# A decoder layer with product-key experts: a third early expert chunk beside each ranking head, and its low half from GpSimd

## The chip, the cores and the metric

One Trainium2 chip, one of its cores. The metric is the device time of one execution in microseconds; less is better. Engines: TensorE (PE; PEld is its weight loads), VectorE (DVE), ScalarE (ACT), GpSimd (POOL), SyncE (SP, which only issues transfers here).

## What is computed

One layer of a decoder over 1024 tokens of width 1024 in float32: attention of two kinds, an output projection, then a mixer that retrieves single-neuron experts by product keys, and a final norm. The change touches the mixer:

```python
def peer(hn, w_pq, sub_keys, u_emb, v_emb):
    q = (t @ w_pq).reshape(-1, PEER_HEADS, 2, PEER_QDIM // 2).astype(jnp.float32)
    sc = jnp.einsum('thpc,hpnc->thpn', q, sub_keys.astype(jnp.float32))
    vals, idx = lax.top_k(sc, PEER_TOPK)
...
    best, flat = lax.top_k(cand.reshape(cand.shape[0], PEER_HEADS, PEER_TOPK * PEER_TOPK), PEER_TOPK)
...
    gate = jax.nn.softmax(best, axis=-1)
...
        act = jax.nn.gelu(jnp.einsum('td,thkd->thk', tc, u_sel).astype(jnp.float32), approximate=False)
        return jnp.einsum('thk,thkd->td', (act * gc).astype(tc.dtype), v_emb[ec])
```

There are 8 heads, 128 keys in each half, so 16384 experts, and 16 experts per token and head.

## The kernel before

The program runs in stages: input projection, attention, output projection (to about 757 us), ranking (`route`), spreading of the gates (`spread_gates`), experts (`run_experts`). Float32 products are made of three products of a 32-bit type of TensorE that keeps fewer bits: high half times high half, high times low, low times high. A tensor x is split by a copy on ScalarE into x_hi and a subtraction x - x_hi into x_lo.

**Experts.** Of the 1024 tokens the first 384 gather their experts' rows one by one; GpSimd fetches a row per token with an indirect DMA, VectorE makes the dot products with u (`dot`), and TensorE the sums over v (`sums`, 128x512, from group 17 on). For the other 640 tokens all 16384 experts are computed densely, in 128 chunks of 128 experts, two chunks (c = 0 and 1) to a group g, 64 groups. A chunk's `activations` are 48 products of 128x320 (two banks of 320 tokens, 24 terms each); Gelu on ScalarE and a product with the gates on VectorE (`gated`) give w, split into w_hi and w_lo. Then `out` makes 60 products of 128x512 per group, and VectorE adds ten results to the output. TensorE's order in group g is: activations of chunk (g+1, 0); row sums; half of `out`; activations of (g+1, 1); row sums; the other half of `out`. `out(g)` waits for v_hi and v_lo of both chunks of g (lines 1842 and 1843). v_hi is made by `copy_v` on ScalarE, which waits until the previous group's last product is done, as v_hi has one buffer per chunk; `split_v` on VectorE follows.

**Early chunks.** Sixteen of the 128 chunks have their activations made ahead, beside the ranking, where TensorE has time: chunks 3, 11, 19, ... (`PRE_STEP`, `PRE_AT`, lines 42 and 43; `place(n)` tells whether chunk n is one). Their activations after Gelu go to DRAM (`scr_act`) and come back into `early`; `activations`, `copy_u`, `gelu`, `split_u` return at once for them.

**Ranking.** Per head: TensorE turns the keys (`turn_keys`), makes the queries for both halves z (`queries`, 96 products of 128x512), and the scores (`scores`, 8 products for each z into one pair of banks). ScalarE copies queries and scores out (lines 1200 and 1213), and splits the next head's weights (w_hi, line 1208). VectorE ranks the scores of z = 0 (`best16`), subtracts w_lo for the next head (line 1415), ranks z = 1, then the pairs; GpSimd sums and multiplies key numbers (line 1306). The order on each engine is written out by hand; heads 2 to 7 carry two early chunks each, one between the two halves' queries and one behind the scores, and four follow the last head. In `early(k)` TensorE first makes the low half of u itself: identity times u_raw minus identity times u_hi, into banks 3 and 7, from which ScalarE copies it (`copy_low`, line 1177). Then come the 48 products of line 1100 into banks 6 and 7. Loops run over pairs of heads on SP, TensorE, ScalarE, GpSimd and VectorE.

Of the kernel before, what the change touches and what calls it, by code (L numbers as in the profile page):

```python
# [41 lines left out]
PRE = 16  # L42
PRE_STEP, PRE_AT = 8, 3
# [934 lines left out]
def route(core, hn_hi, hn_lo, w_raw, keys, slotT, eid, eidT, sgate):  # L978
# [15 lines left out]
    with ExitStack() as ctx:  # L994
# [19 lines left out]
        u_hi, u_lo = sb("u_hi_r", [P, D], f32r), sb("u_lo_r", [P, D], f32r)  # L1014
        minus = sb("minus_ident", [P, P], f32r)
# [32 lines left out]
        def _(sp):  # L1048
            w_v = core.i["w_pq"].rearrange("l (k p) n -> p (l k) n", p=P)
            k_v = core.i["sub_keys"].rearrange("l h z n c -> n (l h) z c")  # L1050
            def load_u(it, b, m):
                sp.wait_ge(low_done, ONE + it * 8 + (b * 2 + m - 4) * 2)
                sp.dma_start(u_raw[:, :], core.i["uT"][bass.ds(it * (4 * PRE_STEP) + (b * 2 + m - 4) * PRE_STEP + PRE_AT, 1), :, :]
                             .rearrange("o p d -> p (o d)")).then_inc(u_in, 16)
# [12 lines left out]
            with sp.Fori(0, NH2 - 1) as it:  # L1067
                for b in range(2):
                    load_head(it + 1, b)
                    load_u(it + 1, b, 0)  # L1070
                    load_u(it + 1, b, 1)
            for b in range(2):
                load_u(NH2, b, 0)
                load_u(NH2, b, 1)
# [5 lines left out]
        def _(pe):  # L1080
            def early(k):
                pe.wait_ge(u_hi_ready, ONE + k + 1)
                for part, bank in ((0, 3), (1, 7)):
                    if part:
                        pe.wait_ge(gelu_ready, ONE + k)
                    else:
                        pe.wait_ge(u_lo_ready, ONE + k * 2)
                    cs = slice(part * BANK, (part + 1) * BANK)
                    nc.tensor.matmul(ps[:, bank, :], core.ident[:, :], u_raw[:, cs], start=True, stop=False)
                    nc.tensor.matmul(ps[:, bank, :], minus[:, :], u_hi[:, cs], start=False, stop=True  # L1090
                                     ).then_inc(low_done, 1)
                for a in range(ACT_BANKS):
                    ts = slice(T0 + a * ACT_COLS, T0 + (a + 1) * ACT_COLS)
                    if a:
# [1132 lines left out]
```

## Time and profile before

| | us |
|---|---|
| median of 3 runs (3358.42 to 3367.15) | 3360.82 |
| profiled execution, its own time | 3365.18 |
| its span | 3363.4 |
| PE busy | 3103.4 (92%) |
| PEld busy | 2420.4 (72%) |
| DVE busy | 2200.9 (65%) |
| ACT busy | 1032.4 (31%) |
| POOL busy | 988.1 (29%) |

Busy time is the sum of an engine's instructions as the profiler took them; consecutive products overlap, so a TensorE that is always busy may still be waiting a little. Differences of start times tell a stretch's length more surely than durations. In the rows, brackets hold the idle time in front of an instruction and what ended it.

### The profile page before, as it was taken

How to read it: one execution, taken by the hardware profiler on the slowest of the kernel's cores; microseconds unless marked ns; L12 is line 12 of the kernel's file. 1: busy time of each engine (PE TensorE's matmuls, PEld its weight loads, DVE VectorE, ACT ScalarE, POOL GpSimd, SP SyncE). 2: the span in 40 equal slices, each digit the busy share in tenths (PEclk: the TensorE clock that was granted, in tenths of full speed). 3: DMA queues.
4: the chain of work that ended last, by engine and by line, in shares of the span. 5: the costliest groups of instructions: out<-in, count | busy, mean ns of one | idle time of the engine just before them, and what ended most of it. 6: DMA issues, size and time to landing. Idle time of an engine off the chain costs nothing.

```text
span 3363.4 us, 47386 instructions
## 1 busy us (share of the span) xinstructions
PE 3103.4 (92%) x17533; PEld 2420.4 (72%) x17533; DVE 2200.9 (65%) x5368; ACT 1032.4 (31%) x1477; POOL 988.1 (29%) x944
## 2 busy tenths in 40 slices
PE   8997999987999866689999999999999999999997
PEld 4444666546787656688988888788778788778785
DVE  2213544336898889958888878777777777454544
ACT  2224655212323279822222222222112221222221
POOL 0000000001222300023333456656556665232322
PEclk9998999998999899999999999999999999999998
DMA  5213010102111125798777799999999999676665
GB/s 191 93 66 125 27 51 26 46 13 98 62 66 51 45 76 165 243 310 284 269 265 260 268 365 376 375 359 371 347 373 371 378 364 350 247 262 220 241 219 199
DMA packets 307046, 715.96 MB, mean 213 GB/s; under 512 B 23952, under 2 KB 141968, under 8 KB 305424
## 3 DMA queue, kind: packets, MB, share of 16 engines
q0 software_dynamic: 110736, 403.23, 32.7%
q1 hardware_dynamic: 173696, 291.54, 24.4%
q10 hardware_dynamic: 22400, 18.37, 1.7%
q8 instruction: 131, 2.15, 0.3%
q14 instruction: 83, 0.68, 0.1%
HBM read 633.88 MB, written 75.50 MB: 211 GB/s over the span
## 4 chain that ended last, share of the span: by engine, by line
PE 53%; DVE 9%; DMA 1%; issue 1%; ACT 0%; POOL 0%; POOLq 0%; ACTq 0%; DVEq 0%; SPq 0%
PE psum L1850 25%; PE psum L1834 23%; PE psum L1877 5%; DVE first L1556 5%; DVE one L1549 1%; DVE second L1559 1%; DVE res L2026 1%; DVE res L2011 0%; DMA rows<-scr_rows 0%; DVE u_lo L1979 0%; DMA v_ring<-v_rows,eidT 0%; DVE w_lo L1996 0%; DVE v_lo L2001 0%; DMA scr_g<-gates 0%; POOL v_ring L1818 0%
## 5 line engine op out<-in xcount | busy, mean ns | idle before, releaser
L1818 POOL DMA_INDIRECT v_ring<-v_rows,eidT x384 | 444.5, 1158 | 623.7 <-PE psum L1877 515.1
L1834 PE MATMUL psum<-hn_hi_e,u_hi 128*128 128x320 f32 x1792 | 557.4, 311 | 10.4 <-PEq L103 5.0
L1834 PE MATMUL psum<-hn_lo_e,u_hi 128*128 128x320 f32 x1792 | 556.6, 311 | 0.0
L1834 PE MATMUL psum<-hn_hi_e,u_lo 128*128 128x320 f32 x1792 | 555.7, 310 | 0.0
L1850 PE MATMUL psum<-v_hi,w_hi 128*128 128x512 f32 x1280 | 513.3, 401 | 19.3 <-DVE coefT L2038 8.9
L2011 DVE TENSOR_TENSOR res<-psum,res 128x512 f32<-128x512 f32 x640 | 433.2, 688 | 130.7 <-PE psum L1850 130.3
L1850 PE MATMUL psum<-v_hi,w_lo 128*128 128x512 f32 x1280 | 503.1, 393 | 0.0
L1850 PE MATMUL psum<-v_lo,w_hi 128*128 128x512 f32 x1280 | 502.8, 393 | 0.0
L1811 POOL DMA_INDIRECT res<-u_rows,eid x288 | 334.9, 1163 | 299.3 <-DVE dots L2026 238.6
L2026 DVE CUSTOM_DVE_ANT_0 res<-res,rows 128x1024 f32<-128x1024 f32 x288 | 350.5, 1222 | 56.0 <-DMA res<-u_rows,eid 45.1
L1918 ACT ACTIVATE psum<-psum 128x640 f32<-128x640 f32 x112 | 77.1, 688 | 941.5 <-PE psum L1834 941.5
L1834 PEld LDWEIGHTS psum<-hn_hi_e,u_hi 128*128 128x128 f32 x1792 | 338.9, 189 | 15.7 <-issue 11.4
L1850 PEld LDWEIGHTS psum<-v_hi,w_hi 128*128 128x128 f32 x1280 | 242.3, 189 | 146.1 <-issue 80.1
L1834 PEld LDWEIGHTS psum<-hn_lo_e,u_hi 128*128 128x128 f32 x1792 | 338.9, 189 | 4.5
L1834 PEld LDWEIGHTS psum<-hn_hi_e,u_lo 128*128 128x128 f32 x1792 | 338.8, 189 | 0.0
L1991 DVE TENSOR_TENSOR w<-psum,w 128x640 f32<-128x640 f32 x112 | 92.3, 824 | 350.0 <-ACT psum L1918 334.6
L1850 PEld LDWEIGHTS psum<-v_hi,w_lo 128*128 128x128 f32 x1280 | 242.4, 189 | 51.8
L1850 PEld LDWEIGHTS psum<-v_lo,w_hi 128*128 128x128 f32 x1280 | 242.5, 189 | 47.1
L1574 PE MATMUL psum<-second,first 128*128 128x128 f32 x1280 | 163.5, 282 | 78.8 <-DVE second L1559 78.2
L1929 ACT ACTIVATE v_hi<-v_raw 128x1024 fp32r<-128x1024 f32 x128 | 128.4, 1051 | 327.6 <-PE psum L1850 327.6
L1574 PEld LDWEIGHTS psum<-second,first 128*128 128x128 f32 x1280 | 150.8, 194 | 91.6 <-DVE first L1556 91.6
L468 PE MATMUL psum<-w_in,hT 128*128 128x512 f32 (+1 forms) x512 | 211.6, 575 | 0.0
(237 smaller groups left out, 4542.9 us busy)
## 6 DMA issues: line engine op xcount, KB each, us to landing
v_raw<-v_rows SPq DMA_DIRECT2D x128, 512.0 KB, 6.8
u_raw<-uT SPq DMA_DIRECT2D x112, 512.0 KB, 6.6
w<-scr_g SPq DMA_DIRECT2D x128, 320.0 KB, 4.6
scr_g<-gates SPq DMA_DIRECT2D x4, 8192.0 KB, 30.9
scr_m<-st_m SPq DMA_DIRECT2D x8, 1024.0 KB, 4.0
w_raw<-in_w_pq SPq DMA_DIRECT2D x8, 1024.0 KB, 6.5
u_raw_r<-uT SPq DMA_DIRECT2D x16, 512.0 KB, 3.6
scr_g<-gates ACTq DMA_DIRECT2D x1, 7680.0 KB, 37.9
```

The lines of the kernel that those rows point to most:

```text
L468: last = nc.tensor.matmul(ps[:, 2 + c, 0:width(c)], hT[:, k, j, :], w_in[:, j, c * BANK:c * BANK + width(c)], start=j == 0, stop=j == KD - 1)
L1556: nc.vector.tensor_scalar(first[:, b, t, :], iota_f[:, :], flat[:, 0, at:at + 1], flat[:, 2, at:at + 1], ALU.is_equal, ALU.mult).then_inc( ...
L1574: last = nc.tensor.matmul(slot, first[:, b, t, :], second[:, b, t, :], start=True, stop=True)
L1811: pool.indirect_dma_start(u_slot(n % U_RING), None, core.i["u_rows"], bass.IndirectOffsetOnAxis(eid[:, n // P, n % P:n % P + 1], 0)).then_ ...
L1818: pool.indirect_dma_start(v_ring[:, m % V_RING, :], None, core.i["v_rows"], bass.IndirectOffsetOnAxis(eidT[:, m // P, t:t + 1], 0)).then_i ...
L1834: last = nc.tensor.matmul(ps[:, a, 0:COLS], x[:, c, j, :], y[:, j, a * COLS:(a + 1) * COLS], start=m == 0, stop=m == len(terms) - 1)
L1850: last = nc.tensor.matmul(ps[:, OUT_AT + F % OUT_BANKS, :], x[:, b, c, i * P:(i + 1) * P], y[:, c, half * BANK:(half + 1) * BANK], start=m ...
L1877: last = nc.tensor.matmul(ps[k * QUAD:(k + 1) * QUAD, SUM_AT + half, :], strip[:, p % 2, at:at + QUAD], v_ring[:, n % V_RING, half * BANK: ...
L1929: nc.scalar.activation(v_hi[:, c, :], v_raw[:, c, :], ACT.Copy).then_inc(v_hi_ready, 1)
L1991: nc.vector.tensor_tensor(half, ps[:, 0:ACTS, 0:COLS], half, ALU.mult).then_inc(w_ready, 1)
L2011: nc.vector.tensor_tensor(r, ps[:, OUT_AT + F % OUT_BANKS, :], r, ALU.add).then_inc(added, 1)
L2026: nc.vector.tensor_tensor_reduce(out=x, in0=x, in1=rows[:, :], scale=1.0, scalar=0.0, op0=ALU.mult, op1=ALU.add, accum_out=dots[:, tile % ...
```

## The change

- 22 early chunks in place of 16: three in each of heads 2 to 7, four behind. They are chunks 3, 8, 13, ..., 108, a step of 5 in place of 8.
- In a head the first stays between the two halves' queries, the second comes behind the second queries and ahead of the scores, the third behind the scores.
- The low half of u is subtracted on GpSimd from u_raw and u_hi (`low`), two of them at the start of a head's work and one in its midst. The identity products and ScalarE's copies of the low half go, and the negative identity.
- On ScalarE a copy of u and a Gelu follow each half's queries, ahead of w_hi and the score copies.
- SP loads three chunks of u per head, each when the subtraction of the last is done. Loops over heads on ScalarE and GpSimd are written out.

```diff
-PRE = 16
-PRE_STEP, PRE_AT = 8, 3
+PER_HEAD, U_BUFS = 3, 1
+PRE = 6 * PER_HEAD + 4
+PRE_STEP, PRE_AT = 5, 3
...
-            def load_u(it, b, m):
-                sp.wait_ge(low_done, ONE + it * 8 + (b * 2 + m - 4) * 2)
+            def load_u(k):
+                sp.wait_ge(u_lo_ready, ONE + k)
...
-            def early(k):
+            def early(k, r):
                 pe.wait_ge(u_hi_ready, ONE + k + 1)
-                for part, bank in ((0, 3), (1, 7)):
...
-                    nc.tensor.matmul(ps[:, bank, :], core.ident[:, :], u_raw[:, cs], start=True, stop=False)
-                    nc.tensor.matmul(ps[:, bank, :], minus[:, :], u_hi[:, cs], start=False, stop=True
-                                     ).then_inc(low_done, 1)
+                pe.wait_ge(gelu_ready, ONE + k)
...
             def head(it, b, chunks=True):
...
                 turn_keys(it, b)
                 queries(it, b, 0)
-                if chunks:
-                    early(it * 4 + b * 2 - 4)
+                chunk(0)
                 queries(it, b, 1)
+                chunk(1)
                 scores(it, b, 0)
                 scores(it, b, 1)
-                if chunks:
-                    early(it * 4 + b * 2 - 3)
+                chunk(2)
...
+            def copy_u(k):
+                act.wait_ge(u_in, ONE + k * 16 + 16)
+                if k >= U_BUFS:
+                    act.wait_ge(act_done, ONE + k + 1 - U_BUFS)
+                nc.scalar.activation(u_hi[:, k % U_BUFS, :], u_raw[:, :], ACT.Copy).then_inc(u_hi_ready, 1)
...
-                    if z == 0 and chunks:
-                        copy_low(h - 2, 0)
-                        gelu(h - 2, 0)
-                        copy_u(h - 2, 1)
-                if split_next:
+                    if chunks:
+                        copy_u(k + 1 + z)
+                        gelu(k + z)
+                if h + 1 < PH:
                     act.wait_ge(w_pq_in, ONE + h * 16 + 32)
                     nc.scalar.activation(w_hi[:, :, :], w_raw[:, :, :], ACT.Copy).then_inc(hi_made, 1)
...
                 if chunks:
-                    copy_low(h - 2, 1)
-                    gelu(h - 2, 1)
+                    gelu(k + 2)
                 exponentials(h)
...
+            copy_u(k)
+            copy_u(k + 1)
+            gelu(k)
+            gelu(k + 1)
             exponentials(PH)
+            copy_u(k + 2)
+            copy_u(k + 3)
+            gelu(k + 2)
+            gelu(k + 3)
...
+            def low(k):
+                pool.wait_ge(u_hi_ready, ONE + k + 1)
+                if k >= U_BUFS:
+                    pool.wait_ge(act_done, ONE + k + 1 - U_BUFS)
+                nc.gpsimd.tensor_tensor(u_lo[:, k % U_BUFS, :], u_raw[:, :], u_hi[:, k % U_BUFS, :].bitcast(f32), ALU.subtract
+                                        ).then_inc(u_lo_ready, 1)
+
+            for h in range(PH):
+                k = (h - 1) * PER_HEAD
+                if h:
+                    low(k)
+                    low(k + 1)
+                pool.wait_ge(keys_ranked, ONE + h + 1)
...
+                    if q == 0 and h:
+                        low(k + 2)
+                if h == PH - 1:
+                    low(k + 3)
```

How this moves instructions, at three places. First TensorE around the scores of a head with early chunks, before (line 1121 queries, 1130 scores, 1089 and 1090 identity products of the chunk behind them):

```order
L1121 MATMUL psum<-hn_hi,w_hi 128x512 x8
L1121 MATMUL psum<-hn_lo,w_hi 128x512 x8
L1121 MATMUL psum<-hn_hi,w_lo 128x512 x8
L1128 REGISTER_ALU
L1130 MATMUL psum<-keysT,peer_qT 128x128 x8
L1127 REGISTER_ALU
L1128 REGISTER_ALU
L1130 MATMUL psum<-keysT,peer_qT 128x128 x8
L1082 REGISTER_ALU
L1087 ISA
L1089 MATMUL psum<-u_raw_r,ident 128x512
L1090 MATMUL psum<-u_hi_r,minus_ident 128x512
```

and of the change (1109 queries, 1089 products of an early chunk, 1118 scores):

```order
L1109 MATMUL psum<-hn_hi,w_hi 128x512 x8
L1109 MATMUL psum<-hn_lo,w_hi 128x512 x8
L1109 MATMUL psum<-hn_hi,w_lo 128x512 x8
L1081 REGISTER_ALU
L1089 MATMUL psum<-hn_hi,u_hi_r 128x320 x8
L1089 MATMUL psum<-hn_lo,u_hi_r 128x320 x8
L1089 MATMUL psum<-hn_hi,u_lo_r 128x320 x8
L1089 MATMUL psum<-hn_hi,u_hi_r 128x320 x8
L1089 MATMUL psum<-hn_lo,u_hi_r 128x320 x8
L1089 MATMUL psum<-hn_hi,u_lo_r 128x320 x8
L1116 ISA
L1118 MATMUL psum<-keysT,peer_qT 128x128 x8
```

The 48 products of a chunk have come between the last queries and the scores.

Next ScalarE between the second half's queries and the scores, before (1200 query copies, 1208 w_hi, 1213 score copies):

```order
L1200 ACTIVATE peer_qT<-psum 128x512
L1199 REGISTER_ALU
L1200 ACTIVATE peer_qT<-psum 128x512
L1207 ISA
L1208 ACTIVATE w_hi<-w_raw 128x2048
L1210 REGISTER_ALU
L1213 ACTIVATE sc<-psum 128x1024
L1210 REGISTER_ALU
L1213 ACTIVATE sc<-psum 128x1024
```

and of the change (1187, 1194, 1198 are the same three; 1164 is the copy of u, 1170 the Gelu, 1173 its store):

```order
L1187 ACTIVATE peer_qT<-psum 128x512 x2
L1164 ACTIVATE u_hi_r<-u_raw_r 128x1024
L1170 ACTIVATE slotT<-psum 128x640
L1173 DMA scr_act<-slotT 128x640
L1194 ACTIVATE w_hi<-w_raw 128x2048
L1198 ACTIVATE sc<-psum 128x1024 x2
```

A copy of u and a Gelu with its store stand ahead of w_hi and the score copies.

Last TensorE at the start of group 18 of the experts stage, before (1834 activations, 1877 row sums, 1850 `out`):

```order
L1834 MATMUL psum<-hn_hi_e,u_hi 128x320
L1834 MATMUL psum<-hn_lo_e,u_hi 128x320
L1834 MATMUL psum<-hn_hi_e,u_lo 128x320
L1877 MATMUL psum<-v_ring,strip 32x512 x8
L1850 MATMUL psum<-v_hi,w_hi 128x512
L1850 MATMUL psum<-v_lo,w_hi 128x512
L1850 MATMUL psum<-v_hi,w_lo 128x512
```

and of the change (1844 `out`, 1871 row sums):

```order
L1844 MATMUL psum<-v_hi,w_hi 128x512
L1844 MATMUL psum<-v_lo,w_hi 128x512
L1844 MATMUL psum<-v_hi,w_lo 128x512
L1871 MATMUL psum<-v_ring,strip 32x512 x8
L1844 MATMUL psum<-v_hi,w_hi 128x512
L1844 MATMUL psum<-v_lo,w_hi 128x512
L1844 MATMUL psum<-v_hi,w_lo 128x512
```

Chunk (19, 0) is number 38, an early one, so the products that stood at the group's start are gone, and `out` of the last group, the row sums and `out` of this group follow one another.

## Rows read from the trace of the kernel before

**Rows 1.** Busy time: us, PE, PEld, DVE, ACT, POOL, granted clock, DMA share, GB/s.
```profile
944.00:992.00 48.00, 44.82 (x239) 38.17 (x238) 43.34 (x232) 14.84 (x19) 13.02 (x21) 1.00 0.18 60
...
1700.00:3363.00 1663.00, 1623.59 (x9358) 1328.74 (x9356) 1136.41 (x1634) 357.71 (x434) 782.29 (x691) 0.99 0.83 311
```

**Rows 2.** Timeline of TensorE, a ranking head: start, us, instruction, [idle before, its releaser].
```profile
942.47 1.02 PE L1089 MATMUL psum<-u_raw_r,ident 128*128 128x512 f32 x2
...
944.65 1.33 PE L1100 MATMUL psum<-hn_hi,u_hi_r 128*128 128x320 f32 x8
...
951.69 2.03 PE L1121 MATMUL psum<-hn_hi,w_hi 128*128 128x512 f32 x8
...
962.89 1.95 PE L1130 MATMUL psum<-keysT,peer_qT 128*128 128x128 f32 x16
...
966.45 2.05 PE L1130 MATMUL psum<-keysT,peer_qT 128*128 128x128 f32 x16 [1.61 <-ACT sc L1213]
...
979.50 2.12 PE L1121 MATMUL psum<-hn_hi,w_hi 128*128 128x512 f32 x8 [1.57 <-DVE w_lo L1415]
```

**Rows 3.** Timeline of ScalarE, the same head and the next one's first score copy.
```profile
953.25 0.70 ACT L1183 ACTIVATE slotT<-psum 128x640 f32<-128x640 f32 x1
...
954.63 1.06 ACT L1172 ACTIVATE u_hi_r<-u_raw_r 128x1024 fp32r<-128x1024 f32 x1 [0.68 <-ACT slotT L1183]
...
963.58 1.90 ACT L1208 ACTIVATE w_hi<-w_raw 128x2048 fp32r<-128x2048 f32 x1
...
965.38 1.02 ACT L1213 ACTIVATE sc<-psum 128x1024 f32<-128x1024 f32 x1
...
1013.71 1.02 ACT L1213 ACTIVATE sc<-psum 128x1024 f32<-128x1024 f32 x1
```

**Rows 4.** Timeline of VectorE, the same head: w_lo for the next head.
```profile
976.98 2.29 DVE L1415 TENSOR_TENSOR w_lo<-w_raw,w_hi 128x2048 fp32r<-128x2048 f32 x1 [0.57 <-DVE top_u L1333]
```

**Rows 5.** Timeline of GpSimd: the same product in two places of a head.
```profile
986.55 2.95 POOL L1306 TENSOR_TENSOR found<-hit,number 128x1600 f32<-128x1600 bf16 x1
...
1012.44 3.69 POOL L1306 TENSOR_TENSOR found<-hit,number 128x1600 f32<-128x1600 bf16 x1
```

**Rows 6.** TensorE at the last early chunk, and the busy time of that stretch.
```profile
1168.33 1.93 PE L1089 MATMUL psum<-u_raw_r,ident 128*128 128x512 f32 x2 [2.32 <-ACT u_hi_r L1172]
...
1172.30 1.33 PE L1100 MATMUL psum<-hn_hi,u_hi_r 128*128 128x320 f32 x8
...
1168.00:1172.00 4.00, 3.67 (x6) 1.71 (x6) 3.86 (x11) 0.88 (x2) 0.00 (x0) 0.57 0.12 46
```

**Rows 7.** Timeline of ScalarE, late experts stage: the start of three groups.
```profile
2467.39 2.01 ACT L1929 ACTIVATE v_hi<-v_raw 128x1024 fp32r<-128x1024 f32 x2 [6.56 <-PE psum L1850]
...
2499.24 2.01 ACT L1929 ACTIVATE v_hi<-v_raw 128x1024 fp32r<-128x1024 f32 x2 [6.55 <-PE psum L1850]
...
2524.07 2.01 ACT L1929 ACTIVATE v_hi<-v_raw 128x1024 fp32r<-128x1024 f32 x2 [3.65 <-PE psum L1850]
```

**Rows 8.** ScalarE, VectorE, TensorE at an early group's start (1641), then a late one's (2435).
```profile
1641.33 2.01 ACT L1929 ACTIVATE v_hi<-v_raw 128x1024 fp32r<-128x1024 f32 x2 [4.49 <-PE psum L1850]
...
1645.63 2.35 DVE L2001 TENSOR_TENSOR v_lo<-v_raw,v_hi 128x1024 fp32r<-128x1024 f32 x2
...
2435.55 2.01 ACT L1929 ACTIVATE v_hi<-v_raw 128x1024 fp32r<-128x1024 f32 x2 [6.55 <-PE psum L1850]
...
2437.24 2.36 DVE L2001 TENSOR_TENSOR v_lo<-v_raw,v_hi 128x1024 fp32r<-128x1024 f32 x2
...
2442.42 1.92 PE L1877 MATMUL psum<-v_ring,strip 128*32 128x512 f32 x16
```

**Rows 9.** Timeline of ScalarE, first experts groups: three more group starts.
```profile
1561.38 2.01 ACT L1929 ACTIVATE v_hi<-v_raw 128x1024 fp32r<-128x1024 f32 x2 [4.49 <-PE psum L1850]
...
1584.60 2.01 ACT L1929 ACTIVATE v_hi<-v_raw 128x1024 fp32r<-128x1024 f32 x2 [3.51 <-PE psum L1850]
...
1613.39 2.01 ACT L1929 ACTIVATE v_hi<-v_raw 128x1024 fp32r<-128x1024 f32 x2 [4.49 <-PE psum L1850]
```

More of the change, by code:

```diff
@@ L1069, in _ @@
                     load_head(it + 1, b)
[L1070 to L1074, printed above, removed]
+                    for j in range(PER_HEAD):
+                        load_u(it * (2 * PER_HEAD) + b * PER_HEAD + j)
+            for k in range(6 * PER_HEAD, PRE):
+                load_u(k)
             sp.wait_ge(parked, 32)
@@ L1152, in _ @@
                 head(it + 1, 1)
-            for k in range(2 * PH - 4, PRE):
-                early(k)
+            for k in range(6 * PER_HEAD, PRE):
+                early(k, k % 2)
             pe.wait_ge(slot_ready, 1)
@@ L1238, in exponentials @@
                 nc.scalar.activation(ex[:, :, :], ex[:, :, :], ACT.Exp).then_inc(ex_ready, 1)
-            nc.scalar.activation(minus[:, :], core.ident[:, :], ACT.Copy, scale=-1.0).then_inc(minus_ready, 1)
             act.wait_ge(w_pq_in, ONE + 16)
@@ L1246, in _ @@
             first_head()
-            head(1, 1, chunks=False)
-            with act.Fori(0, NH2 - 2) as it:
-                head(it * 2 + 2, 0)
-                head(it * 2 + 3, 1)
-            head(PH - 2, 0)
-            head(PH - 1, 1, split_next=False)
-            for m in range(2):
-                copy_u(PH - 2, m)
-                copy_low(PH - 2, m)
-                gelu(PH - 2, m)
+            for h in range(1, PH):
+                head(h)
+            k = 6 * PER_HEAD
+            copy_u(k)
+            copy_u(k + 1)
+            gelu(k)
+            gelu(k + 1)
             exponentials(PH)
-            for m in range(2):
-                copy_u(PH - 1, m)
-                copy_low(PH - 1, m)
-                gelu(PH - 1, m)
+            copy_u(k + 2)
+            copy_u(k + 3)
+            gelu(k + 2)
+            gelu(k + 3)
             for m in range(2):
@@ new lines, in _ @@
+            for h in range(PH):
[4 more added lines that the diff above has]
+                pool.wait_ge(keys_ranked, ONE + h + 1)
+                pool.wait_ge(found_ready, ONE + h * NQ)
+                near_sums(nc.gpsimd, own)
+                pair_sums(nc.gpsimd, own, number, top_key)
+                pool.sem_inc(number_ready, 1)
+                for q in range(NQ):
+                    n = h * NQ + q
+                    pool.wait_ge(hit_ready, ONE + n * 2 + 2)
+                    pool.wait_ge(summed, ONE + n * 2)
+                    for z, src in ((0, near), (1, number)):
+                        own.mark(nc.gpsimd.tensor_tensor(
+                            founds[z][:, :, :, :], hits[z][:, q % 2, :, :, :],
+                            src[:, q * QT:(q + 1) * QT, :].rearrange("p i (c o) -> p i c o", o=1)
+                            .to_broadcast([P, QT, (NN, NC_)[z], HALF]), ALU.mult))
+                    own.sync()
+                    pool.sem_inc(found_ready, 1)
+                    if q == 0 and h:
+                        low(k + 2)
+                if h == PH - 1:
+                    low(k + 3)
```

73 lines of the change are left out of this document (20 added, 53 removed).

## The prediction

> **What bounds the kernel now.** I read the stretches first. In the ranking stage (about 758 to 1186 us) neither engine is full: TensorE is busy 44.82 and VectorE 43.34 of 48 us, at the full granted clock; from 1700 us on TensorE is busy 1623.59 of 1663 us [rows 1]. So the experts stage is TensorE's, and the ranking stage needs its waits read one by one.
>
> TensorE's rows of one head [rows 2] show the two waits. It stands 1.61 us in front of the second scores, until ScalarE has copied out the first, and 1.57 us in front of the next head's queries, until VectorE has made w_lo. Since both release it late, I look for a ring. It is this: ScalarE copies the first scores (965.38), VectorE ranks them and makes w_lo (begun 976.98), TensorE begins the queries (979.50) and works through queries, an early chunk and queries to the next first scores, and ScalarE copies those (1013.71) [rows 2 to 4]. The turn is 48.33 us. Copy to queries is 979.50 - 965.38 = 14.12; TensorE's scores begin at 962.89, 2.49 ahead of the copy; the rest, 31.72, is TensorE without a pause: 11.3 and 11.2 of queries and 9.22 of chunk. The head's second chunk lies outside the ring, in TensorE's shadow behind the scores.
>
> **The change, part by part.**
>
> Identity products out. Four per chunk took 944.65 - 942.47 = 2.18 us; the chunk proper takes 951.69 - 944.65 = 7.04 [rows 2]. ScalarE's two copies of the low half go as well; they ran beside the chunk's own products.
>
> A third chunk per head. By the order of TensorE's instructions two chunks now stand between a head's first queries and its scores, one behind. The ring's stretch on TensorE goes from 31.72 to 31.72 - 2.18 + 7.04 = 36.58. The shadow chunk only gets shorter.
>
> ScalarE ahead of the score copy. In ScalarE's new order a copy of u, a Gelu with its store, and w_hi all stand between the second queries' copies and the copy of the first scores. The copy of u and the Gelu wait for the chunk that ends just as the scores begin; w_hi, which was ready to go at 963.58, is queued behind them. From the end of that chunk: some 0.2 to wake, 0.95 to 1.06 for the copy of u, 1.25 to 1.38 from a Gelu's start to the next instruction, 1.80 for w_hi [rows 3]. That is 4.2 to 4.4 instead of 2.49; I take 4.3. The second scores and VectorE's ranking stand behind this copy.
>
> The new turn: 14.12 + 36.58 + 4.3 = 55.0 us, 6.7 more. Five turns lie between the heads with chunks, 33.3 us, and the first such head pays 4.86 for its own longer stretch: 38.2 us.
>
> The clock. A turn now has two longer pauses of TensorE: before the second scores 5.3 - 1.95 = 3.4 us, and before the queries 18.4 - 14.7 = 3.7 us, counted from the start of the first scores (14.7: the second scores from 5.4 on, 1.9, a chunk of 7.04, the keys 0.4). A pause of 2.32 us had the clock granted at the lower level behind it, 0.57 in that stretch, where a chunk's identity products took 1172.30 - 1168.33 = 3.97 instead of 2.18: 1.8 us lost [rows 6]. Pauses of 1.6 us had none of this [rows 1, 2]. A slow stretch behind the first pause falls in the shadow and shortens the second to about 1.9, between the two cases; one behind the second is paid. I take a half of 1.8 in each of six heads, 5 us; the ends are 0 and six times 2.7 (two instants of it). Ranking so far: +43.
>
> GpSimd's subtraction. The rows have no 128x1024 of it. The nearest is 128x1600, 2.95 us with VectorE in short work and 3.69 beside VectorE's ranking [rows 5]; by size that makes 1.9 to 2.4, with 3.69 itself as the upper end. I take 2.2, since all are plain two-input products. It costs nothing as long as it lands before a chunk's 17th product, 2.35 us behind the chunk's start. The tightest is the first one of a head: GpSimd is free for it some 27 us behind the first scores (before, 989.50 - 962.89 = 26.6), so it ends near 30; its chunk begins at 18.4 + 11.3 = 29.7 and needs it at 32. The others have over 5 us. SP's next load of u waits for the subtraction and has 5 us or more before ScalarE asks. Here the Trainium skill speaks against the change: "GPSIMD Engine Reference", Key points, says that GpSimd shares its SBUF interfaces with VectorE and contends with VectorE instructions that have two SBUF inputs. The 3.69 against 2.95 agrees that one of the two pays. By my rows VectorE has 55.0 - 48.3 = 6.7 us and more to spare in a turn and the cost is 0; what it is if that is not enough is a rival below.
>
> The last four chunks. They lose 2.18 each, but the next chunk's start now waits for the previous Gelu, with its table load, and one of them for GpSimd, which comes free only after VectorE's first totals of the last head. I take 0, between -5 and +5.
>
> The experts stage. A chunk done early is skipped there. Until now all sixteen were the odd chunk of their group, whose products stand in the middle; skipping one shortens a late group from 31.84 to 24.83 us, 7.0 us [rows 7, 8]. With a step of 5, eleven of the 22 are even. An even chunk's products stand at a group's start, and they cover the making of v_hi and v_lo, which cannot begin before the previous group's last product: in a late group v_lo ends 2437.24 + 2.36 = 2439.60, 4.05 behind the start of v_hi and 4.3 behind the group's start [rows 8]. Without the chunk TensorE has only the row sums there (1.92), then stands 2.3 us: 7.0 - 2.3 = 4.7 gained, and 1.8 less when the clock falls as in [rows 6]. I take 3.4. In the groups before the row sums begin (up to group 16) v_lo ends 1645.63 + 2.35 = 1647.98, 6.65 behind v_hi's start, 6.9 behind the group's [rows 8]: nothing is gained and the clock costs, -1 each. Even the odd ones bring less there, as VectorE fills up: two groups of 27.94 became 23.22 + 28.79, a gain of 3.9 [rows 8, 9].
> Late groups: eleven odd before, 77 us; seven odd and eight even after, 49 + 27 = 76. First groups: five odd before, 19.5; four odd and three even after, 15.6 - 3 = 12.6. So six more chunks are skipped and the stage gets 8 us longer. Ends: 4 shorter (no clock loss, first even ones +1), 18 longer.
>
> Sum: 43 + 8 = 51 us on the profiled execution's 3365.18, 3416; its median over the runs is 4.4 lower, so 3412.
>
> **Rivals.**
> 1. Every early chunk pays its 7.0. Then the experts stage gives 6 x 7.0 = 42, the ranking takes 43: 3362, no difference. For it: all sixteen odd ones late do. Against: v_lo's end in [rows 8]. 6 in 100.
> 2. Faster. TensorE's own work in a turn is 22.5 + 3 x 7.04 + 3.8 + 0.4 = 47.8 us, less than the 48.33 of today. Place: the second scores and the chunks; if the ranking of the first scores overlapped the added chunk, the turn would stay at 48.3, and with rival 1's 42 us the time is 3361 - 42 = 3319. It decides as soon as the turn grows by less than 42 / 6 = 7.0 us and the even chunks pay in full. Against: both chunks stand ahead of the scores. 7 in 100.
> 3. GpSimd and VectorE get in each other's way. Three subtractions of up to 3.69 us, 11 us a turn, against VectorE's 6.7 to spare: 4 us in six turns, 24 more: 3436. Speaks for it the 3.69 of [rows 5]. The rows alone leave VectorE a spare that covers two of the three. What the Trainium skill says in "GPSIMD Engine Reference", Key points, is the rule by which it would come about. 10 in 100.
> 4. The clock stays at its upper level in all the new pauses: ranking +38, experts -2: 3397. 15 in 100.
> That the change does not do what it says is excluded by the order of instructions: 22 chunks, three in each of six heads.
>
> **The numbers.** 62 in 100 for the forecast, 3412. The range takes in rival 4 and most ends of the clock and the even chunks, 3386 to 3432, and leaves out rivals 1 and 2 and rival 3's upper half. A measurement of this kernel tells 0.3%, 10 us, from no change; rival 2 is faster (0.07), rival 1 the same (0.06), all others are slower (0.87).
>
> **What would show it.** Copies of the first scores some 55 us apart; w_hi behind a Gelu; pauses of 3 to 4 us ahead of the second scores and 2 to 4 ahead of the queries; the granted clock down once or twice a turn; subtractions of 1.9 to 2.4 us with no product waiting for them. In the experts stage late groups of 24.8 (odd) and 27 to 29 us (even), with a pause of 2.3 us ahead of the outputs. Turns under 50 us or even groups of 25 would prove me wrong.

## The result, and the profile after

The changed kernel takes 3418.34 us (median of four runs) against 3361.80 for the kernel before: ratio 1.0163, 95% interval 1.0143 to 1.0183. One of the four ran at a lower granted clock throughout (0.842 in place of 0.967) and took 3655.94 us; the ratio leaves it out, and the median of the other three is 3417.95. The change makes the kernel 56 us slower by these medians, 55 by the ratio; the forecast was 3412 with a range of 3386 to 3432. The profiled execution took 3418.72 us, its span 3416.6.

The busy time of stretches of the changed kernel (us, PE, PEld, DVE, ACT, POOL, granted clock, DMA share, GB/s): a turn (from one head's queries to the next head's), the clock's fall just before it, and the experts stage over as long a stretch as in [rows 1].

```profile
1057.30:1111.00 53.70, 50.45 (x274) 45.76 (x274) 44.31 (x231) 13.83 (x17) 20.28 (x24) 0.94 0.22 70
1043.50:1050.30 6.80, 5.69 (x24) 5.69 (x25) 5.56 (x38) 2.08 (x3) 1.34 (x1) 0.50 0.27 77
...
1745.00:3408.00 1663.00, 1603.42 (x9149) 1305.81 (x9151) 1132.44 (x1634) 349.15 (x423) 801.85 (x694) 0.98 0.83 311
```

Neither TensorE nor VectorE is full in the turn, as before, but the turn is longer. Its parts are in ScalarE's timeline between two first-score copies:

```profile
1039.68 1.06 ACT L1164 ACTIVATE u_hi_r<-u_raw_r 128x1024 fp32r<-128x1024 f32 x1 [6.50 <-PE psum L1089]
1040.65 0.69 ACT L1170 ACTIVATE slotT<-psum 128x640 f32<-128x640 f32 x1
...
1041.74 1.91 ACT L1194 ACTIVATE w_hi<-w_raw 128x2048 fp32r<-128x2048 f32 x1 [0.40 <-ACT slotT L1170]
1043.55 1.01 ACT L1198 ACTIVATE sc<-psum 128x1024 f32<-128x1024 f32 x1
...
1098.01 1.01 ACT L1198 ACTIVATE sc<-psum 128x1024 f32<-128x1024 f32 x1
```

and in TensorE's timeline of the same head:

```profile
1039.42 1.95 PE L1118 MATMUL psum<-keysT,peer_qT 128*128 128x128 f32 x16
1044.61 3.78 PE L1118 MATMUL psum<-keysT,peer_qT 128*128 128x128 f32 x16 [3.24 <-ACT sc L1198]
...
1056.20 0.38 PE L1097 MATMUL psum<-ident,keys 128*128 128x128 f32 x2
1057.31 2.13 PE L1109 MATMUL psum<-hn_hi,w_hi 128*128 128x512 f32 x8 [0.73 <-DVE w_lo L1409]
...
1093.88 1.95 PE L1118 MATMUL psum<-keysT,peer_qT 128*128 128x128 f32 x16
```

Score copy to queries is 1057.31 - 1043.55 = 13.76, queries to scores 36.57, scores to their copy 1098.01 - 1093.88 = 4.13 (ScalarE is in the copy of u_hi, the Gelu and w_hi when the scores are done): a turn of 54.46 us. The turns alternate a little with the head, in the kernel before between 47.99 and 48.33; this one stands against 47.99, and the next kind, 54.82, in which copy to queries is 14.11, against 48.33 [rows 2 to 4]. The pause ahead of the second scores is 3.24 us, twice that of before; the second scores behind it take 3.78 instead of 2.05, the clock granted 0.50. The pause ahead of the next queries has shrunk to 0.73.

The periods of the first-score copies in us (start of one to start of the next, six heads with chunks):

| kernel | first head with chunks | the five turns behind it |
|---|---|---|
| before | 50.10 | 48.33, 47.99, 48.33, 47.99, 47.84 |
| changed | 56.63 | 57.45, 54.48, 54.82, 54.46, 53.08 |

That is 6.5 more in the first and 33.8 more in the five. The 57.45 is the one turn in which the clock fell ahead of the queries and not ahead of the second scores; TensorE's timeline there:

```profile
877.86 2.05 PE L1118 MATMUL psum<-keysT,peer_qT 128*128 128x128 f32 x16 [3.25 <-ACT sc L1198]
...
890.91 3.78 PE L1109 MATMUL psum<-hn_hi,w_hi 128*128 128x512 f32 x8 [3.75 <-DVE w_lo L1409]
```

The last head has no next weights to split, so its score copy is not behind w_hi, and the turn that ends there is the shortest, 53.08. From the last first-score copy to the spreading of the gates the changed kernel needs 84.3 us (1151.1 to 1235.4), the kernel before 82.1. So 42.5 us of the loss are in the ranking.

The experts stage has the rest. Group starts in ScalarE's timeline, early (an even chunk is skipped between the two), then late (of the three intervals the second holds an even skip, the others none):

```profile
1576.28 2.00 ACT L1923 ACTIVATE v_hi<-v_raw 128x1024 fp32r<-128x1024 f32 x2 [4.49 <-PE psum L1844]
1605.63 2.01 ACT L1923 ACTIVATE v_hi<-v_raw 128x1024 fp32r<-128x1024 f32 x2 [4.49 <-PE psum L1844]
...
2266.05 2.01 ACT L1923 ACTIVATE v_hi<-v_raw 128x1024 fp32r<-128x1024 f32 x2 [6.56 <-PE psum L1844]
2297.88 2.00 ACT L1923 ACTIVATE v_hi<-v_raw 128x1024 fp32r<-128x1024 f32 x2 [6.55 <-PE psum L1844]
2326.91 2.01 ACT L1923 ACTIVATE v_hi<-v_raw 128x1024 fp32r<-128x1024 f32 x2 [6.56 <-PE psum L1844]
2358.74 2.01 ACT L1923 ACTIVATE v_hi<-v_raw 128x1024 fp32r<-128x1024 f32 x2 [6.55 <-PE psum L1844]
```

and TensorE's wait in the two groups with an even skip, from its timeline, and the page's group of that line (busy, mean ns of one, idle time before and what ended most of it):

```profile
1583.18 0.77 PE L1844 MATMUL psum<-v_hi,w_hi 128*128 128x512 f32 x1 [7.00 <-DVE v_lo L1995]
...
2302.18 0.47 PE L1844 MATMUL psum<-v_hi,w_hi 128*128 128x512 f32 x1 [2.54 <-DVE v_lo L1995]
```

```profile
L1844 PE MATMUL psum<-v_hi,w_hi 128*128 128x512 f32 x1280 | 519.1, 406 | 55.9 <-DVE v_lo L1995 40.0
```

The late group with an even skip takes 29.03 instead of 31.83: 2.8 gained. All eight gain 25.8 us together (2.4 to 4.4), the seven odd ones 7.0 each. The early one takes 29.35 where its neighbours take 27.9: TensorE stands 7.00 us for v_lo, and the skip costs 1.4. From the first v_hi to the last the stage takes 1869.8 us, before 1857.8; 14.1 of it is lost up to group 17, 2.1 is gained behind it. TensorE reaches the first v_hi 2.4 us sooner after the spreading, so the stage as a whole is 9.6 longer.

### The profile page after: what moved, and what is told of

Its sections match the earlier page's. It is cut to its first block, busy times and chain, and to the rows that moved or that the text cites. A ratio compares the mean times of both kernels' runs of the same rounds, so it can differ in the third digit from the quotient of the medians.

```text
span 3416.6 us, 47096 instructions
## 1 busy us (share of the span) xinstructions
PE 3098.9 (91%) x17437; PEld 2429.4 (71%) x17437; DVE 2203.6 (64%) x5362; ACT 1013.4 (30%) x1444; POOL 1058.2 (31%) x966
## 4 chain that ended last, share of the span: by engine, by line
PE 51%; DVE 10%; DMA 1%; issue 1%; ACT 0%; POOL 0%; POOLq 0%; ACTq 0%; DVEq 0%; SPq 0%
PE psum L1844 25%; PE psum L1828 21%; PE psum L1871 5%; DVE first L1550 5%; DVE one L1543 1%; DVE res L2020 1%; DVE v_lo L1995 1%; DVE res L2005 1%; DVE second L1553 1%; DMA rows<-scr_rows 0%; DVE u_lo L1973 0%; DMA v_ring<-v_rows,eidT 0%; DVE w_lo L1990 0%; DMA scr_g<-gates 0%; POOL v_ring L1812 0%
## 5 line engine op out<-in xcount | busy, mean ns | idle before, releaser
L1812 POOL DMA_INDIRECT v_ring<-v_rows,eidT x384 | 452.7, 1179 | 613.0 <-PE psum L1871 508.6
L1828 PE MATMUL psum<-hn_hi_e,u_hi 128*128 128x320 f32 x1696 | 527.1, 311 | 10.1 <-PEq L104 4.9
L1828 PE MATMUL psum<-hn_lo_e,u_hi 128*128 128x320 f32 x1696 | 526.4, 310 | 0.0
L1828 PE MATMUL psum<-hn_hi_e,u_lo 128*128 128x320 f32 x1696 | 525.6, 310 | 0.0
L1805 POOL DMA_INDIRECT res<-u_rows,eid x288 | 337.1, 1170 | 305.1 <-DVE dots L2020 243.5
L1828 PEld LDWEIGHTS psum<-hn_hi_e,u_hi 128*128 128x128 f32 x1696 | 320.6, 189 | 15.2 <-issue 11.1
L1828 PEld LDWEIGHTS psum<-hn_lo_e,u_hi 128*128 128x128 f32 x1696 | 320.4, 189 | 4.3
L1828 PEld LDWEIGHTS psum<-hn_hi_e,u_lo 128*128 128x128 f32 x1696 | 320.4, 189 | 0.0
```

What stands on the lines that cost most here:

```text
L1805: pool.indirect_dma_start(u_slot(n % U_RING), None, core.i["u_rows"], bass.IndirectOffsetOnAxis(eid[:, n // P, n % P:n % P + 1], 0)).then_ ...
L1812: pool.indirect_dma_start(v_ring[:, m % V_RING, :], None, core.i["v_rows"], bass.IndirectOffsetOnAxis(eidT[:, m // P, t:t + 1], 0)).then_i ...
L1828: last = nc.tensor.matmul(ps[:, a, 0:COLS], x[:, c, j, :], y[:, j, a * COLS:(a + 1) * COLS], start=m == 0, stop=m == len(terms) - 1)
```

## Experiments

Each was run beside the kernel before; ratios are to it, with 95% intervals. Turns are read as in the table above.

**Odd chunks only.** `e1_odd22`, the changed kernel with

```diff
-PRE_STEP, PRE_AT = 5, 3
+PRE_STEP, PRE_AT = 6, 3
+PLACES = [PRE_AT + PRE_STEP * k for k in range(6 * PER_HEAD)] + [111, 117, 121, 127]
```

and the load of u, the skip and the wait of the experts stage by this list.

> The changed kernel with the same 22 early chunks, but all of them odd ones (3, 9, ... 105, then 111, 117, 121, 127) where the change takes 3, 8, 13, ... 108. Theory (a late even chunk that is skipped saves 3.4 us and a late odd one 7.0): in the changed kernel's trace the seven late odd groups are 7.0 us below 31.84 and the eight late even ones 2.4 to 4.4 below; here every late group that is skipped is an odd one, so the eight or nine even ones gain some 3.5 to 4 each, and the early groups change by a few us: the experts stage 28 to 40 us shorter than the changed kernel's, 3380 to 3391 us in all, ranking unchanged (turns of 54.5 us). Rival (what a skip saves does not hang on whether the chunk is odd): 3418, within 5.

3366.25 us, ratio 1.0013 (1.0003 to 1.0022): 52 us less than the changed kernel, same turns (53.08 to 57.48). That is faster than the 3380 to 3391 expected. Behind group 17 the stage is 35.4 shorter (16 odd skips of 7.0 are 112 us, in place of 49 + 25.8), up to there 14.4, which the expectation had at a few. The edit moves one chunk as well: 16 of the 22 lie behind group 17, where the change has 15, and that alone is worth 7.0 of the 35.4. In ScalarE's timeline an odd skip's interval in this kernel is

```profile
2250.90 2.01 ACT L1925 ACTIVATE v_hi<-v_raw 128x1024 fp32r<-128x1024 f32 x2 [6.56 <-PE psum L1846]
2276.31 2.01 ACT L1925 ACTIVATE v_hi<-v_raw 128x1024 fp32r<-128x1024 f32 x2 [3.51 <-PE psum L1846]
2308.15 2.01 ACT L1925 ACTIVATE v_hi<-v_raw 128x1024 fp32r<-128x1024 f32 x2 [6.55 <-PE psum L1846]
```

25.4 against 31.8 (most are 24.8). Where the skipped chunks lie, their parity above all, is worth 50 us in the stage, more than the whole loss in the ranking.

**Even chunks in the kernel before.** `e2_even16`:

```diff
-PRE_STEP, PRE_AT = 8, 3
+PRE_STEP, PRE_AT = 8, 4
```

> The kernel before with its 16 early chunks one further on each (4, 12, 20, ...: all even) and nothing else changed. Theory: its eleven late skips give 3.4 us in place of 7.0, so about 40 us more in the late groups, and the five early ones, which are odd before and save about 4 us there, save nothing or cost 1 us: about 20 to 25 us more. Sum 3361 + 40 to 65, about 3415. Ranking unchanged (turns of 48.3 us). Rival (parity costs nothing): 3361, within 5.

3428.16 us, ratio 1.0196 (1.0179 to 1.0213), 65 us more with turns as before (47.84 to 48.37): the upper end. Behind group 17 it is 34.5 us (40 expected). Up to there it is 30.8 (20 to 25 expected): the five odd skips are gone, and of the even ones, which are four there, each makes its interval 1.0 to 1.7 us longer. The interval that holds an even skip in this kernel, ScalarE's timeline:

```profile
2073.35 2.00 ACT L1929 ACTIVATE v_hi<-v_raw 128x1024 fp32r<-128x1024 f32 x2 [6.55 <-PE psum L1850]
2102.14 2.01 ACT L1929 ACTIVATE v_hi<-v_raw 128x1024 fp32r<-128x1024 f32 x2 [6.55 <-PE psum L1850]
```

28.79 against 31.84. On the pages, TensorE's idle time ahead of the first products of `out`, and what ended most of it, is with even chunks only, then with odd ones only:

```profile
L1850 PE MATMUL psum<-v_hi,w_hi 128*128 128x512 f32 x1280 | 519.9, 406 | 69.0 <-DVE v_lo L2001 60.9
```

```profile
L1846 PE MATMUL psum<-v_hi,w_hi 128*128 128x512 f32 x1280 | 511.8, 400 | 23.1 <-DVE res L2007 11.6
```

So it is shown from both sides that even skips gain less than odd ones. That the wait for v_lo is what limits them is read from these rows; no run made v_lo earlier.

**w_hi ahead.** `e3_w_hi_first`, the changed kernel with ScalarE's order behind the second queries changed:

```diff
+                    if z == 1 and h + 1 < PH:
+                        act.wait_ge(w_pq_in, ONE + h * 16 + 32)
+                        nc.scalar.activation(w_hi[:, :, :], w_raw[:, :, :], ACT.Copy).then_inc(hi_made, 1)
                     if chunks:
                         copy_u(k + 1 + z)
                         gelu(k + z)
-                if h + 1 < PH:
...
```

> The changed kernel, with ScalarE's copy of w_hi put ahead of the copy of u_hi and the gelu behind the second queries, so that the first score copy does not wait for it. In the changed kernel's trace the scores end at about 1041.4 and their copy begins at 1043.55, behind w_hi (1.91 us). Theory (the ring of score copy, ranking, queries and chunks sets the turn, and this delay is in it): the five turns after the first are 1.5 to 2.1 us shorter, and the pause ahead of the second scores goes from 3.24 to about 1.4 us: 8 to 10 us less, 3409. Rival (the turn is set by TensorE's own sum, its pauses only move): 3418, and the pause ahead of the queries grows by what the one ahead of the scores loses.

3412.41 us, ratio 1.0147 (1.0129 to 1.0165), 6 us less by the medians, 5 by the ratios, where 8 to 10 were expected. The pause ahead of the second scores went to 1.50 as expected. The first head took 54.97 instead of 56.63 and the first turn 54.63 instead of 57.45. But the other turns are 54.28, 54.63, 54.26 and 54.64: three of them only 0.2 shorter, and the last, which had no w_hi ahead of its score copy, 1.6 longer. TensorE's timeline shows why:

```profile
1039.21 2.05 PE L1118 MATMUL psum<-keysT,peer_qT 128*128 128x128 f32 x16 [1.50 <-ACT sc L1198]
...
1051.91 2.53 PE L1109 MATMUL psum<-hn_hi,w_hi 128*128 128x512 f32 x8 [3.38 <-DVE w_lo L1409]
1054.24 3.20 PE L1109 MATMUL psum<-hn_lo,w_hi 128*128 128x512 f32 x8
1057.29 2.03 PE L1109 MATMUL psum<-hn_hi,w_lo 128*128 128x512 f32 x8
```

and the busy time of a stretch there:

```profile
1053.20:1056.60 3.40, 3.40 (x10) 2.68 (x9) 3.37 (x9) 0.00 (x0) 0.45 (x1) 0.53 0.00 0
```

With the second scores early and at the full clock, TensorE is done early and now stands 3.38 us ahead of the queries. Behind that pause the clock falls to 0.53, and the first two groups of products take 1057.29 - 1051.91 = 5.38 us, where two take 3.8 at the full clock: 1.6 us lost, on the path. In the changed kernel the pauses lie the other way round: the long one ahead of the scores, its slow stretch in the shadow. Neither the theory (8 to 10 us) nor its rival (nothing gained) had this; it is a new theory, tried below.

**A thin subtraction.** `e4_thin_sub`, the changed kernel with

```diff
-                nc.gpsimd.tensor_tensor(u_lo[:, k % U_BUFS, :], u_raw[:, :], u_hi[:, k % U_BUFS, :].bitcast(f32), ALU.subtract
+                cols = D if k == 0 else 8
+                nc.gpsimd.tensor_tensor(u_lo[:, k % U_BUFS, 0:cols], u_raw[:, 0:cols],
+                                        u_hi[:, k % U_BUFS, 0:cols].bitcast(f32), ALU.subtract
```

> The changed kernel, with GpSimd's subtraction cut to 8 of the 1024 columns for all early chunks but the first: the low halves of those chunks are left stale, so the expert activations of 21 of the 22 early chunks lack their low part. Every other instruction stays, at its place. Theory (the subtraction and its contention with VectorE lie beside other work in the turns, and cost only in the tail behind the last head, where TensorE waits 6.88 and 1.74 us for it): 3 to 8 us less, 3410 to 3415, turns of 54.5 us as they were. Rival (GpSimd and VectorE hold each other up, and that sets the turn): each of the six turns loses 2 to 3 subtractions of 2.35 us, 25 to 40 us less in all, 3380 to 3393.

3411.16 us, ratio 1.0147 (1.013 to 1.0164), 7 us less by the medians, 5 by the ratios, turns of 57.50, 54.54, 54.82, 54.47 and 53.08 as they were: the rival falls. The stretch behind the last first-score copy is 80.0 us instead of 84.3. Another 3 us are in the experts stage (1866.8 against 1869.8, and 1866.4 in the kernel before this one), whose code is the same: a late even skip takes 27.4 or 29.0 us, as the clock stays or falls behind its pause of 2.54 us, and this comes out otherwise from one kernel to the next.

**Two chunks per head.** `e5_two_per_head`, the changed kernel without its third chunk; the other lines that place chunks follow.

```diff
-PER_HEAD, U_BUFS = 3, 1
+PER_HEAD, U_BUFS = 2, 1
...
-PRE_STEP, PRE_AT = 5, 3
+PRE_STEP, PRE_AT = 8, 3
...
                 chunk(0)
                 queries(it, b, 1)
-                chunk(1)
                 scores(it, b, 0)
                 scores(it, b, 1)
-                chunk(2)
+                chunk(1)
```

> The change without its third chunk: GpSimd subtracts and the identity products are gone as in the changed kernel, but two chunks run per head at the places of the kernel before (one between the queries, one behind the scores), 16 in all, the same 16 as in the kernel before. Theory (the ring of score copy, ranking, queries and the chunks between them sets the turn): the identity products and their waits, 2 to 4 us, leave the ring of 48.33 us, so turns of 45 to 46.5 us if VectorE's own sum of some 46.8 us lets them, and six heads give 8 to 14 us: 3347 to 3353; the experts as before. Rival A (a longer pause ahead of the queries costs as much clock as the ring gains): turns of 48, 3358 to 3363. Rival B (GpSimd's subtraction sits in the path or holds VectorE up): turns over 48.5, 3364 or more.

3371.88 us, ratio 1.0035 (1.0021 to 1.0049), the time of rival B but not its turns, since I had set the subtractions behind the last head one place too late for two chunks: there TensorE waited 12.27 us once, and that stretch took 103.5 us. The turns are 47.70, 47.35, 47.69, 45.81, 47.21: rival A but for one. In four of the five a pause of 3.1 to 3.7 us ahead of the queries had the lower clock behind it; in the turn of 45.81 the pause (3.38) had none. That turn shows the ring as the theory had it.

**The same, the end mended.** `e8_tail`:

```diff
                 if h:
                     low(k)
+                if h == PH - 1:
+                    low(k + 1)
...
-                        low(k + 1)
+                        low(k + 1 + (h == PH - 1))
                 if h == PH - 1:
-                    low(k + 2)
                     low(k + 3)
```

> The kernel with two chunks per head and GpSimd's subtraction, with the subtraction of its second and third chunk behind the last head one place earlier in GpSimd's order. There TensorE waited 12.27, 7.12 and 6.4 us, and the stretch from the last first-score copy (1098.4) to the spreading of the gates (1202.0) took 103.6 us, where the kernel before takes 82.2 (1109.5 to 1191.7). Theory: a half of these 21 us or more comes back, 3372 - 10 to 20 = 3352 to 3362, turns of 47.7 us as they were. Rival (the tail waits for VectorE or the Gelus): 3372, within 4.

3352.29 us, ratio 0.9976 (0.9967 to 0.9984), the turns within 0.02 of the last kernel's. Replacing the identity products alone, with the chunks as before, is worth some 0.2%.

**Filling the pause.** `e9_fill` is that kernel, and `e10_fill3` the one with w_hi ahead (eight there), with products of no use, into a bank that nobody reads:

```diff
                 chunk(1)
+                for _ in range(9 if chunks else 0):
+                    nc.tensor.matmul(ps[:, 3, :], hn_hi[:, 0, 0:P], hn_hi[:, 0, 0:BANK], start=True, stop=True)
```

> The kernel with two chunks per head and the mended order behind the last head, and with nine products of 128x512 of no use, some 2.1 us, for TensorE behind the second chunk of each of six heads, in the pause of 3.4 to 3.7 us that stands ahead of the queries. Theory (that pause is long enough for the clock to be granted at its lower level when the queries begin, which costs 1.7 us in the ring, while pauses of 1.6 us leave it alone): the pause falls to 1.3 to 1.6 us, the queries run at the full clock, turns go from 47.7 to 46.0 to 46.4 us, five turns, 6 to 9 us less than without the products. Rival A (the clock is no part of it, the ring and VectorE are): same time, within 3 us, turns of 47.7. Rival B (TensorE is the bound): 2.1 us more in each head, 10 to 12 us slower.

> The changed kernel with w_hi ahead of the copy of u_hi (3412, turns of 54.28 to 54.64), and with eight products of 128x512 of no use, 1.9 us, behind the third chunk of each head, in the pause of 3.39 to 3.76 us ahead of the queries. Theory (in the turns the earlier score copy gained 1.8 us, and the longer pause, with the clock at its lower level behind it, took them back): pause of 1.5 to 1.9 us, no lower clock, turns of 52.6 to 52.9, 8 to 11 us less than that kernel: about 3402. Rival A (clock no part of it): 3412, turns of 54.4. Rival B (TensorE is the bound): 1.9 us more per head, 3423.

TensorE's timeline and the busy time of two turns, first of the kernel with the mended end, then of the same with the filling:

```profile
968.00 0.38 PE L1097 MATMUL psum<-ident,keys 128*128 128x128 f32 x2
972.12 2.62 PE L1109 MATMUL psum<-hn_hi,w_hi 128*128 128x512 f32 x8 [3.74 <-DVE w_lo L1409]
974.54 3.12 PE L1109 MATMUL psum<-hn_lo,w_hi 128*128 128x512 f32 x8
```

```profile
972.10:1065.70 93.60, 83.46 (x453) 73.23 (x453) 86.74 (x463) 24.85 (x30) 35.82 (x46) 0.98 0.19 62
```

```profile
970.60 2.23 PE L1135 MATMUL psum<-hn_hi 128*128 128x512 f32 x9
972.67 0.38 PE L1097 MATMUL psum<-ident,keys 128*128 128x128 f32 x2
974.18 2.13 PE L1109 MATMUL psum<-hn_hi,w_hi 128*128 128x512 f32 x8 [1.12 <-DVE w_lo L1411]
976.15 2.02 PE L1109 MATMUL psum<-hn_lo,w_hi 128*128 128x512 f32 x8
```

```profile
974.10:1066.00 91.90, 86.29 (x470) 75.29 (x470) 86.50 (x463) 25.30 (x31) 35.81 (x46) 1.00 0.19 63
```

The pause goes from 3.74 to 1.12 and the clock stays at 1.00. Turns of 47.70, 47.34, 47.70, 45.81, 47.22 become 46.17, 45.79, 46.19, 45.81, 45.67: 6.1 us less with more work on TensorE. With three chunks, turns of 54.3 to 54.6 become 52.75 to 53.10, except the first (54.62), where the clock fell once more behind a pause of 1.9 us; 6.1 us less in the five. The theory of the clock holds, and both rivals fall. In the whole time: 3350.31 (0.9964, 0.9951 to 0.9976), 2 us less than without the filling (4 by the ratios) where 6 to 9 were expected; 2.6 of it went again between the last first-score copy and the first v_hi, and the rest is not settled. And 3406.27 (1.0135, 1.012 to 1.015), 6 us less than with w_hi ahead alone (4 by the ratios), where 8 to 11 were expected.

**The second chunk between the scores.** `e6_between_scores`, the changed kernel with

```diff
                 queries(it, b, 1)
-                chunk(1)
                 scores(it, b, 0)
+                chunk(1)
                 scores(it, b, 1)
                 chunk(2)
```

and on ScalarE the copy of u_hi and the Gelu for it behind the first score copy, the third Gelu behind the exponentials. `e7_between_odd` adds the 22 odd places.

> The changed kernel with its second chunk of each head moved from ahead of the scores to between the two scores (ScalarE's copy of u_hi and gelu for it move behind the first score copy, and the gelu of the third chunk behind the exponentials); same 22 chunks. Theory (two chunks in the ring cost the ranking its 43 us; TensorE's own sum is less than the ring): one chunk in the ring gives 13.6 us to the queries, two queries of 11.6, a chunk of 8.9, 2 of scores and 1.5 of waits, about 39 to 46, so the turn falls to what TensorE has to do: 54.46 less its two pauses (3.24 and 0.73) and less the 2.6 us that the low clock took is 47.9, with nothing to wait for between the scores. Turns of 47.9 to 50, six heads: 28 to 40 us less, 3378 to 3390. Rival A (VectorE or GpSimd, 46.8 us of VectorE's sum and the subtraction ahead of the second look-up, now waits for the later second scores): turns of 51 to 53, 3395 to 3408. Rival B (the chunks' places do not matter): 3418.

> The previous edit (the second chunk between the scores) together with the 22 odd chunks. Theory: the two gains add, 52 us of the odd chunks (3366 against 3418) and 28 to 40 of the order in the ranking: 3326 to 3338, faster than both the kernel before (3362) and the changed one. Rival (they do not add, the experts start in another state or the ranking does not shorten): 3345 or more.

3369.87 us, ratio 1.0025 (1.0013 to 1.0037): 48 us less than the changed kernel, more than the 28 to 40 expected. The turns are 48.30, 47.05, 48.91, 46.46, 47.17 and the first head 47.88; I had left out that the first head and the first turn, 56.63 and 57.45 in the changed kernel, gain most. One of the turns in ScalarE's timeline (48.91, the longest):

```profile
962.91 1.02 ACT L1198 ACTIVATE sc<-psum 128x1024 f32<-128x1024 f32 x1
...
1011.82 1.01 ACT L1198 ACTIVATE sc<-psum 128x1024 f32<-128x1024 f32 x1
```

With the odd places 3322.21, ratio 0.9879 (0.9862 to 0.9896): faster than both kernels, and below the expected range of 3326 to 3338. The busy time of two of its turns and of the experts stage:

```profile
962.00:1057.70 95.70, 95.49 (x553) 86.38 (x552) 85.36 (x462) 29.14 (x35) 40.25 (x49) 1.00 0.24 79
1700.00:3312.00 1612.00, 1575.53 (x9057) 1281.26 (x9055) 1125.01 (x1623) 345.80 (x419) 786.95 (x691) 0.99 0.85 319
```

TensorE is busy 95.49 of 95.70 us at the full clock: no pause is left ahead of scores or queries, and two turns take 95.4 us, TensorE's own sum of 47.7 us each, with three chunks in them.

## Why the prediction came out as it did

- **The ring, and the chunk in it.** Right in place and size. Queries to scores was put at 36.58 and is 36.57, scores to their copy 4.3 and is 4.13, copy to queries 14.12 and is 14.11 in the heads that the rows were taken from, 13.76 in the others. The turn without clock was put at 55.0; it is 54.8 in the one kind of head, 54.5 in the other, and 53.1 in the last, where w_hi is missing. Moving the second chunk, and ScalarE's work for it, out of the stretch (between the scores) takes the whole loss back, and this is what shows the ring.
- **The first head.** 4.86 was wrong: it is 6.5. I left out that ScalarE's later score copy, 1.8 us, delays this head too. With w_hi ahead the head takes 54.97, 4.9 more than before, which is the term as I had it.
- **The clock.** 5 us for a fall behind the pause ahead of the queries. This step failed. The clock fell there once, in the first turn (57.45); in the others it fell behind the pause ahead of the second scores, slowed the shadow's work and closed the second pause to 0.7 to 1.0 us. The path paid 2.6 us once. The price of 1.8 that I took from [rows 6] was too low for this fall, which stood nearer to the 2.7 of the upper end; in the later kernels a fall was worth 1.5 to 1.9. Above all the place was wrong.
- **Behind the last head.** 0 was taken; it is 2.2. TensorE waits 6.88 and 1.74 us for the subtraction there. With the thin subtraction the stretch is 4.3 shorter. It lies within the ends of 5.

```profile
1175.38 2.50 PE L1089 MATMUL psum<-hn_hi,u_lo_r 128*128 128x320 f32 x8 [6.88 <-POOL u_lo_r L1278]
...
1204.67 2.50 PE L1089 MATMUL psum<-hn_hi,u_lo_r 128*128 128x320 f32 x8 [1.74 <-POOL u_lo_r L1278]
```

- **The ranking's sum.** 43 against 42.5 measured: 1.7 too little for the first head and 2.2 for the end, 2.4 too much for the clock and 2.1 for the five turns without it (33.3 against 31.2). That it fits is partly luck.
- **The subtraction.** 2.2 us, range 1.9 to 2.4: 21 of the 22 take 2.34 to 2.41 and one, behind the last head, 3.09, and in the turns it costs nothing, as the thin one shows. But its cover was thinner than I worked out: the first one of a head ends at 1070.73, and the product that needs it starts at 1070.95. I had 2 us there; it has 0.2. GpSimd's row, and TensorE's:

```profile
1068.33 2.40 POOL L1278 TENSOR_TENSOR u_lo_r<-u_raw_r,u_hi_r 128x1024 fp32r<-128x1024 f32 x1 [0.33 <-POOL found L1296]
```

```profile
1070.95 1.33 PE L1089 MATMUL psum<-hn_hi,u_lo_r 128*128 128x320 f32 x8
```

- **Even and odd skips.** That even skips gain less was right, as both parity experiments show. Late odd 7.0 (7.0), late even 3.2 on average (3.4): in the first six, 4.4 where the clock stayed (4.7 forecast) and 2.8 where it fell (2.9). The first groups were mis-sized: an even skip costs 1.3 to 2.7 us there instead of 1, and the fifth odd skip of before lies in the turn to group 17, where it gives 7.2 and not 3.9: 36.8 us without it, 29.6 with it. So the groups up to 17 lost 14.1 where I had 7. The late ones gained 2 where I had lost 1: I gave all eleven late odd skips of the kernel before 7.0, but two of them lie in the turns to groups 33 and 49, 33.7 us where the changed kernel, without a skip, takes 38.7, and 28.6 against 33.6 in `e2_even16`, again without a skip: 5 each. With the 2.4 us ahead of the first v_hi the stage is 9.6 longer, forecast 8.
- **Rivals.** The first falls: even skips do not give 7.0. The second, faster, gave a turn of TensorE's own sum, 47.8, if the ranking of the first scores overlapped an added chunk. The change does not do this; the last two kernels do, and have that turn. The third falls in the turns by the thin subtraction. The fourth, no loss by the clock, is nearly so in the ranking (2.6); in the experts stage the clock fell behind four of six pauses of 2.54 to 2.63 us.

## What to carry to other kernels

When work is put beside a ring, ask for each place in it whether it lies between the last wait and the thing waited for: with a chunk of 7 us ahead of the scores, and ScalarE's work for it, a turn cost 6.5 more, with both between the scores nothing. Ask of work that is skipped later what it covered there. And where one engine has two pauses in a turn, add the clock to the sum: a gain of 1.8 us that turned pauses of 3.2 and 0.7 into 1.5 and 3.4 was given back but for 0.2.

## What the runs showed of the hardware

In these kernels the granted clock fell behind TensorE's longer pauses and stayed up behind its short ones, with both outcomes in between. Pauses of 0.8 to 1.7 us in the turns left it at 1.00; behind one of three of 1.9 us it fell, and in the experts stage of `e2_even16` behind two of five of 1.95 us; behind four of six of 2.54 to 2.63 us in the changed kernel, and there also behind four of five of 3.24 or 3.25 us ahead of the second scores (not behind the first, at 877.86); behind five of five of 3.4 to 3.8 us with w_hi ahead, and four of five of 3.1 to 3.7 us with two chunks. So the length of one pause does not settle it. Where it fell it was 0.50 to 0.53, the 1.2 GHz level. The Trainium skill, "TensorE: Matmul & The Clock Gate", Part 1, has the clock set by how busy TensorE has been recently, and the filled pauses agree: 2.1 us of useless products gave back 1.5 us a turn.

A subtraction on GpSimd can hold up a VectorE instruction that has only one input. The changed kernel, VectorE's timeline and then GpSimd's, and last VectorE's with the thin subtraction:

```profile
1077.36 0.20 DVE L1392 CAST eid<-expert 128x48 f32 x1
...
1077.59 1.91 DVE L1394 CAST expert_i<-expert 128x80 int32<-128x80 f32 x1
```

```profile
1077.04 2.40 POOL L1278 TENSOR_TENSOR u_lo_r<-u_raw_r,u_hi_r 128x1024 fp32r<-128x1024 f32 x1 [6.31 <-ACT u_hi_r L1164]
```

```profile
1077.28 0.19 DVE L1396 CAST expert_i<-expert 128x80 int32<-128x80 f32 x1
```

The CAST ends at 1079.50 and the subtraction at 1079.44: it waits for it to end and takes 1.91 us instead of 0.19. The same CAST takes 1.89 to 2.31 us in four heads of the changed kernel and 0.19 in all of them with the thin subtraction. Not every such instruction is held: the CAST of 128x48 at 1077.36 began inside the same subtraction and took its 0.20. The Trainium skill, "SBUF — State Buffer", section "SBUF: two separate sides", calls the port pair of the two engines an exclusive lock that is held for the whole instruction; this row agrees. My prediction had looked at instructions with two inputs alone. It cost the turns nothing, as the thin subtraction shows: VectorE waits for ScalarE in each turn (5.56 us at 1044.70) and makes it up there.
